# Last early steps moved to score banks, the first residual loads ahead of two row loads, three attention outputs moved to a projection bank

## The edit

The `r` chunks leave the `pj` sequence. Each is one step of three matmuls in its own score bank (0 to 3), counted by a new semaphore `last_done`; two of them come before the last step of the third unit, two behind it, and VectorE adds them in that order. The load of a weight unit into the slot of such a chunk waits for `last_done` too. In layer 1 the two row loads (`g_row`, `b_row`) come behind the first two residual loads, and these wait for the last logits, no longer for the last gated output. The attention outputs of three tiles (the last one of pair 6, tiles 0 and 1 of pair 7) go to a `pj` bank and no longer wait for the logits of the tile two ahead of them; the first `p` chunk waits until the last of them is read.

```diff
+def last_steps(layer):
+    return [c._replace(index=4 * layer + i, kind="r", k0=KT - 1, steps=1) for i, c in enumerate(sorted(EARLY[layer], key=lambda c: c.pair))]
...
-    row += [("r", o, n, o, KT - 1, 1) for o in range(2) for n in early] + [("o", 2, 1, 2, 0, KT)]
+    row += [("o", 2, 1, 2, 0, KT)]
...
+    def out_bank(layer, g):
+        aside = 0 <= g - (TILE0[layer] + (PAIRS - 1) * TILES[layer] - 1) < 3
+        return (pj[EARLY[layer][1].index % 2][:, 0:P], True) if aside else (ps_out, False)
...  SyncE, load_unit and load_out
+            if n - W_SLOTS in LAST_END:
+                sp.wait_ge(last_done, LAST_END[n - W_SLOTS])
...
             for n in range(2):
                 load_res(layer, n)
+            if layer == 1:
+                sp.wait_ge(gated, TILE0[1] + PAIRS * TILES[1])
+                for dst, src in ((g_row, "ln_g3"), (b_row, "ln_b3")):
+                    sp.dma_start(dst[:, :], bass.AP(tensor=a[src].tensor, offset=0, ap=[[0, P], [1, D]])).then_inc(rows_loaded, 16)
...
-        sp.wait_ge(gated, TILE0[1] + PAIRS * TILES[1])
-        for dst, src in ((g_row, "ln_g3"), (b_row, "ln_b3")):
-            sp.dma_start(dst[:, :], bass.AP(tensor=a[src].tensor, offset=0, ap=[[0, P], [1, D]])).then_inc(rows_loaded, 16)
         load_out(1)
...  TensorE, outputs
-            pe.wait_ge(logit_done, min(s + 6, STEP0[layer] + 2 * PAIRS * TILES[layer]))
+            out, aside = out_bank(layer, g)
+            if not aside:
+                pe.wait_ge(logit_done, min(s + 6, STEP0[layer] + 2 * PAIRS * TILES[layer]))
+            elif t == TILES[layer] - 1:
+                after(pe, pj_free[EARLY[layer][1].index % 2], EARLY[layer][1].index // 2)
...
-                    mm = pe.matmul(ps_out[r, :], v[:, tile, r], prob_t[:, g % 2, h, c, :], start=c == 0,
+                    mm = pe.matmul(out[r, :], v[:, tile, r], prob_t[:, g % 2, h, c, :], start=c == 0,
...  TensorE, attention
                 if pair == PAIRS - 1:
+                    if t == 3:
+                        pe.wait_ge(gated, g - 1)
...
+        def last_step(layer, c):
+            last_pair_there(layer, c)
+            consumed(pe, next(e for e in EARLY[layer] if (e.pair, e.n) == (c.pair, c.n)))
+            slot, w = c.unit % W_SLOTS, slice(c.k0 * P, (c.k0 + 1) * P)
+            product(bank(c.index % 4)[:, 0:c.tn], (w_hi[:, slot, w], w_lo[:, slot, w]),
+                    (u_hi[:, c.k0, c.t0:c.t0 + c.tn], u_lo[:, c.k0, c.t0:c.t0 + c.tn]), True, True).then_inc(last_done, 1)
...  TensorE, output_projection
             for c in third[1 - layer:]:
                 work(layer, [(c, 0, KT - 1)])
+            for c in LAST[layer][:2]:
+                last_step(layer, c)
             for c in third:
                 last_pair_there(layer, c)
                 work(layer, [(c, KT - 1, KT)])
+            for c in LAST[layer][2:]:
+                last_step(layer, c)
...  VectorE, gate_output, residual_sum and output_sums
-            out, y = ps_out, y_tile(layer, y_buf[layer][pair % 2], t)
+            (out, _), y = out_bank(layer, g), y_tile(layer, y_buf[layer][pair % 2], t)
...
+            if c.kind == "r":
+                dve.wait_ge(last_done, c.index + 1)
+                dve.scalar_tensor_tensor(out, bank(c.index % 4)[:, 0:c.tn], g, add, ALU.mult, ALU.add)
+                return
...
-            for c in OUTS[layer][len(EARLY[layer]):-len(AGAIN[layer])]:
+            n = len(EARLY[layer])
+            third = OUTS[layer][n:n + (2, 1)[layer]]
+            for c in LAST[layer][:2] + third + LAST[layer][2:]:
+                residual_sum(layer, c)
+            for c in OUTS[layer][n + len(third):-len(AGAIN[layer])]:
                 residual_sum(layer, c)
```

More of the change, by code:

```diff
@@ L151 @@
 EARLY = tuple([c for c in row if c.kind == "p"] for row in OUTS)
+LAST = tuple(last_steps(layer) for layer in range(2))
+LAST_END = {c.unit: c.index + 1 for row in LAST for c in row}
 AGAIN = tuple(row[-len(again):] for row, again in zip(OUTS, OUT_AGAIN))
@@ L424, in build @@
     ada_loaded, ada_done = sem("ada_loaded"), sem("ada_done")
+    last_done = sem("last_done")
     pj_done, pj_free = sem("pj_done"), [sem("pj_free0"), sem("pj_free1")]
@@ L1831, in residual_sum @@
                 add = res[:, place, span]
+            g = ada[:, 24 * layer + 16 + o, c.n // 2:c.n // 2 + 1]
+            if c.kind == "r":
+                dve.wait_ge(last_done, c.index + 1)
+                dve.scalar_tensor_tensor(out, bank(c.index % 4)[:, 0:c.tn], g, add, ALU.mult, ALU.add)
+                return
             dve.wait_ge(pj_done, c.index + 1)
-            g = ada[:, 24 * layer + 16 + o, c.n // 2:c.n // 2 + 1]
             dve.scalar_tensor_tensor(out, pj[c.index % 2][:, 0:c.tn], g, add, ALU.mult, ALU.add).then_inc(pj_free[c.index % 2], 1)
```

## The program it belongs to

```python
y = (o * jax.nn.silu(g)) @ w_out            # o: attention output, g: gate
h = layer_norm_2(DEEPNORM_ALPHA * h + gate[:, None, :] * y, ln_g[i], ln_b[i])
```

## Where the time went without the edit

| | |
|---|---|
| time, median of 3 runs | 2069.14 us (2068.91 to 2070.28) |
| profiled execution: its own time, its span | 2074.76 us, 2072.9 us |
| mean granted TensorE clock | 0.983 of full speed |
| TensorE (PE) busy | 1998.6 us (96%) |
| VectorE (DVE) busy | 1077.8 us (52%) |
| ScalarE (ACT) busy | 832.3 us (40%) |
| GpSimd (POOL) busy | 822.3 us (40%) |
| DMA, mean | 75 GB/s |

### Profiler output for the unedited kernel

The page is one execution under the profiler, slowest core; times in us unless marked ns, Lnnn a source line. Parts: engine busy times, 40 slices in busy tenths (PEclk is TensorE's granted clock), DMA queues, the critical chain, the costliest instruction groups (busy, mean ns, idle before and its releaser), DMA issues.

```text
span 2072.9 us, 36871 instructions
## 1 busy us (share of the span) xinstructions
PE 1998.6 (96%) x14882; PEld 1657.1 (80%) x14882; DVE 1077.8 (52%) x2223; ACT 832.3 (40%) x1636; POOL 822.3 (40%) x586
## 2 busy tenths in 40 slices
PE   7999999999999899999999899999999999999896
PEld 6888888888887788888888788778888888888774
DVE  5566467667754555556666623724434334334526
ACT  4100100100137366556666510744555555555401
POOL 3433333423456523212212435545435445445446
PEclk9999999999999999999999899999999999999898
DMA  4322322322232310100000323221111111112143
GB/s 158 132 101 92 111 82 92 112 92 82 81 102 83 113 34 22 34 34 34 35 22 24 132 95 110 77 92 46 47 52 52 47 46 51 51 42 87 47 142 122
DMA packets 48471, 156.01 MB, mean 75 GB/s; under 512 B 5296, under 2 KB 8240, under 8 KB 48176
## 3 DMA queue, kind: packets, MB, share of 16 engines
q1 hardware_dynamic: 47296, 152.40, 21.6%
q10 hardware_dynamic: 1008, 1.27, 0.2%
HBM read 132.94 MB, written 20.71 MB: 74 GB/s over the span
## 4 chain that ended last, share of the span: by engine, by line
PE 64%; POOL 3%; DVE 3%; issue 2%; ACT 1%; DMA 1%; DVEq 0%; SPq 0%; POOLq 0%
PE psum L851 15%; PE psum L853 14%; PE psum L852 14%; PE psum L1034 8%; PE psum L986 7%; PE psum L1002 5%; DMA w_raw<-weights_in 1%; POOL act_buf L703 1%; POOL w_lo L691 1%; PE psum L860 1%; DVE logits L1703 1%; POOL rstd L714 1%; PE psum L1012 0%; ACT logits L1292 0%; POOL act_buf L701 0%
## 5 line engine op out<-in xcount | busy, mean ns | idle before, releaser
L851 PE MATMUL psum<-u_hi,w_hi 128*128 128x512 f32 (+1 forms) x1440 | 547.1, 380 | 14.8 <-POOL w_lo L691 7.7
L689 POOL CAST w_hi<-w_raw 128x1024 fp32r<-128x1024 f32 x140 | 156.6, 1119 | 949.9 <-DMA w_raw<-weights_in 949.9
L852 PE MATMUL psum<-u_lo,w_hi 128*128 128x512 f32 (+1 forms) x1440 | 528.2, 367 | 0.0
L853 PE MATMUL psum<-u_hi,w_lo 128*128 128x512 f32 (+1 forms) x1440 | 528.1, 367 | 0.0
L691 POOL TENSOR_TENSOR w_lo<-w_raw,w_hi 128x1024 fp32r<-128x1024 f32 x140 | 350.7, 2505 | 11.2
L851 PEld LDWEIGHTS psum<-u_hi,w_hi 128*128 128x128 f32 x1440 | 274.3, 190 | 69.1 <-issue 16.3
L853 PEld LDWEIGHTS psum<-u_hi,w_lo 128*128 128x128 f32 x1440 | 274.7, 191 | 45.4
L852 PEld LDWEIGHTS psum<-u_lo,w_hi 128*128 128x128 f32 x1440 | 274.7, 191 | 39.2
L1292 ACT ACTIVATE logits<-logits,neg_max 128x640 f32<-128x640 f32 (+2 forms) x288 | 226.6, 787 | 82.3 <-DVE neg_max L1703 81.2
L1314 ACT ACTIVATE prob_t<-psum 128x320 f32<-128x320 f32 (+1 forms) x288 | 119.1, 414 | 265.3 <-PE psum L1002 265.2
L1301 ACT ACTIVATE logits<-logits,row_rec 128x640 f32<-128x640 f32 (+1 forms) x288 | 218.5, 773 | 0.0
(11 more groups left out here) (157 smaller groups left out, 3005.3 us busy)
## 6 DMA issues: line engine op xcount, KB each, us to landing
w_raw<-weights_in SPq DMA_DIRECT2D x140, 512.0 KB, 3.5
w_ada<-w_ada_in SPq DMA_DIRECT2D x48, 512.0 KB, 3.4
residual<-act_buf SPq DMA_DIRECT2D x4, 2048.0 KB, 7.6
tab<-bias_tab_in SPq DMA_DIRECT2D x16, 496.5 KB
res<-residual SPq DMA_DIRECT2D x26, 256.0 KB, 3.5
act_buf<-x_t_in SPq DMA_DIRECT2D x8, 512.0 KB, 13.5
staged<-a_y SPq DMA_DIRECT2D x6, 640.0 KB, 2.9
y_all<-staged SPq DMA_DIRECT2D x6, 640.0 KB, 10.9
```

What stands on the lines that cost most here:

```text
L689: pool.tensor_copy(w_hi[:, slot, :], w_raw[:, slot, :]).then_inc(w_hi_done, 1)
L851: pe.matmul(out, wh, xh, start=first, stop=False)
L852: pe.matmul(out, wh, xl, start=False, stop=False)
L853: return pe.matmul(out, wl, xh, start=False, stop=last)
```

## On the chip

Run time stayed within half a per cent, down by 0.25%.

| | before | changed |
|---|---|---|
| time, median of 8 runs each | 2069.22 us (2067.56 to 2070.28) | 2065.24 us (2062.40 to 2065.75) |
| ratio, 95% interval | | 0.9975 (0.9966 to 0.9985) |
| profiled execution: its own time, its span | 2074.76 us, 2072.9 us | 2065.18 us, 2063.4 us |

The account below looks back on a forecast made before the run. The prediction took TensorE (96% busy) to bound the kernel, though it waits at the change. Its terms, 4.2 + 2.35 + 1.5 = 8 us saved, gave 2061.2 us, range 2058.3 to 2065.2 us.

Parts of the forecast that it names:

- Layer 1's end: Behind layer 1's attention, four eighth steps in their own banks need 2.8 us instead of 7.0: 4.2 us saved.
- Layer 0's end: Behind layer 0's attention, six steps need about 3.15 us of matmuls instead of 5.5 us: 2.35 us saved.
- The outputs aside in layer 0: Layer 0's last pair: GpSimd's first low part, ending near 1164.5, pins the early chunks; nothing gained.
- The outputs aside in layer 1: Layer 1's last pair: outputs no longer wait for logits, 1.99 us a tile; 1.5 us of three waits reach the end.
- strongest way to slower: Ahead of both layers' early chunks: longer idle gaps, half clock for some 30 matmuls each, 12 us, 2073 us; slower 0.04.

## Afterwards

### Why the prediction was right in direction and twice too large

The changed kernel took 2065.24 us, 4.0 us less than before and 0.04 us above the range that was given, where 2061.2 us and 8 us less were forecast (2069.14 less the 8.05 us of the three terms is 2061.1). The main cause of the gain is the end of both attention layers, where TensorE no longer waits in the last steps of the early chunks: 4.5 and 2.35 us by the traces, where 4.2 and 2.35 were forecast. With the score banks and the load order alone, the attention outputs back in their old place, the kernel took 2061.19 us (2060.46 to 2063.42, 5 runs), 8.6 us less than the kernel before in the same sitting (ratio 0.9964, 0.9952 to 0.9976). So the third part of the change, the attention outputs in a projection bank, which was forecast to gain 1.5 us, lost time instead. Between that kernel and the changed one, timed in two sittings, lie 4.0 us by the medians and 2.3 us by the ratios to the kernel before (0.9964 and 0.9975, with overlapping intervals). In one sitting a kernel with the outputs aside and only the load order undone took 2066.00 us (2062.91 to 2068.04): 4.8 us more, of which the load order has 1.0 by the traces.

That the forecast of 2061.2 us is the time of the kernel without the third part is chance: it counted on that part's 1.5 us.

**Layer 1's end, forecast 4.2 us: right.** In the kernel before, the first eighth step had to wait for the third unit's sum, and that for a residual load queued behind two row loads; VectorE waited 5.66 us and TensorE 2.53 us, and 5.72 and 2.63 us when it was profiled again. In the changed kernel neither waits, and from the softmax's last reciprocal to the end of the kernel it takes 109.5 us instead of 113.9 and 114.1: 4.5 us. The load order alone, in the kernel before, gave 3.4 us of that in the trace and 2.65 us in the median (ratio 0.9987, 0.9978 to 0.9995); the score banks alone gave 3.5 us. They cure the same wait, so together they are worth 4.5 and not 6.9.

**Layer 0's end, forecast 2.35 us: right.** Behind layer 0's attention six steps, three of 512 columns and three of 256, took 5.5 us with alternating banks and 3.15 us back to back, the very sum of their matmuls. From layer 0's last reciprocal to layer 1's first, the five traced kernels with the score banks took 165.35 to 165.80 us and the three traces without them 167.86 to 168.74. The weights came in time: the next unit's split ended at 1216.55, and TensorE came to it at 1216.84 without a wait.

**The outputs aside in layer 0, forecast nothing: as forecast in the traces.** The prediction said that GpSimd's low parts pin the early chunks there. In seven of eight traces the first early chunk starts 0.1 to 0.2 us behind GpSimd's first low part, with the outputs aside or not, and where that lies depends on when the earlier pairs' outputs have landed; in the eighth, with the outputs in place, it starts 3.7 us behind it, after a tile's scores. The three parts were read as 3.3 us each, their mean; in the kernel before the first took 2.90 us and ended at 1164.11, and the chunk started at 1164.21. Over eight traces the pair took 55.3 to 59.3 us, without an order by where the outputs were. By the medians, the kernel with the outputs aside in layer 0 only is 1.6 us slower than the one with none aside (2062.75 against 2061.19 us); they are of two sittings, their runs overlap, no trace shows a cause, and whether layer 0 loses anything is open.

**The outputs aside in layer 1, forecast 1.5 us of gain: this step failed.** In the kernel before, the outputs of three tiles wait for later logits, some 2 us each; the prediction said that 1.5 us of these waits would reach the end. The wait for the logits did go, but the work behind it could not start: the next tile's scores wait until VectorE has taken the gated output, VectorE takes it behind its split of an earlier pair's output, and that split waits for GpSimd's cast. The two gated outputs that TensorE waited for came 10.1 and 18.6 us behind GpSimd's last weight cast, and in five traces with the outputs in place 10.1 to 10.2 and 17.6 or 18.6 us: no earlier. The outputs and the turned (transposed) probabilities, 2 to 3 us of work a tile, had filled that wait; done ahead of it, they left TensorE idle for 3.82 and 3.72 us in one piece, where in the kernel that has them in place and the other two parts of the change it is idle for 1.81 and 1.88 us ahead of the outputs and for 0.76 and 0.80 us behind them. Behind the two long waits the granted clock was 0.58 and 0.54, mostly the level of 1.2 GHz, and the first six early matmuls started 0.43 us apart and more instead of 0.23.

That the clock carries some 2 us of this is shown by filling the waits. With ten unused matmuls in each of the two, the clock was 0.90 in the stretch of the first ten and 1.00 behind it, layer 1's last pair of heads, from the softmax reciprocals of its first tile to those of its last, took 48.43 us instead of 50.37, and the kernel 2062.74 us instead of 2065.24. With the outputs in place in layer 1 alone it took 2062.75 us and the pair 48.62 us. So in layer 1 the outputs aside cost about 2 us by these traces and 2.5 us by the medians, and the traces show no gain from them even when the clock is held: 48.43 us against 47.70 and 48.62 in place.

Size and place are less firm than the mechanism. The intervals of these ratios (0.9970, 0.9959 to 0.9981, and 0.9970, 0.9961 to 0.9980) overlap with the changed kernel's (0.9975, 0.9966 to 0.9985). And the lower clock at layer 1's early chunks does not come from the outputs aside alone: in two traces of the kernel before, with the outputs in place, nine and three early matmuls started 0.43 us apart and more and the pair took 50.97 and 48.80 us; with the load order alone changed it was nine, and 51.06 us. The two long pairs are of executions 5.5 and 4.3 us above their kernels' medians, that of the changed kernel is of one at its median. That the outputs in place escape it more often is therefore read from the times (2061.19 and 2062.75 us in place in layer 1, 2065.24 and 2066.00 aside), not from one pair of traces.

The Trainium skill, page "TensorE: Matmul & The Clock Gate", section "What's actually happening", says of the clock that "the default state is throttled, and activity releases the throttle". The trace agrees: behind a stretch of 4.0 us in which TensorE was busy for 0.19 us the clock was 0.58, behind one of 4.5 us with 0.81 us busy it was 0.54, and 1.00 again behind 5.47 us of work; with the waits filled it was 1.00 from 1919 to 1937.

The prediction's strongest way to slower was this mechanism, denser tiles that gather the idle time into one long wait ahead of the early chunks. It was priced at 12 us, 30 matmuls at half rate in each of two layers, and slower was given a chance of 0.04; in the trace of the changed kernel it was the scores and six early matmuls in layer 1, about 2 us.

Sum by the traces, an estimate, as the loss is counted against the filled kernel: 4.5 and 2.35 us gained, 2 us lost, 4.85 us; by the medians 4.0.

### What to carry to other kernels

Before a wait is taken away, read what the engine waits for next: if that is pinned by another chain, here GpSimd's casts and VectorE's splits, the work done earlier only moves the idle time, and if the clock then falls ahead of a dense stretch of matmuls, that stretch pays, here at 0.43 us a matmul instead of 0.23. Two cures of the same wait are not to be added: at the end of layer 1 the score banks alone gave 3.5 us, the load order alone 3.4, and both 4.5. A median of a few runs hides part of a gain when an execution's last pairs vary by 2 to 4 us, so compare stretches over several traces, and see how far each traced execution lies from its kernel's median.

### What was not expected of the hardware

- One kernel's executions differ by what happens in the last pairs: the kernel before took 2065.53 to 2074.78 us in 23 runs, and its two traces differ by 4.0 us in layer 0's last pair and by 2.2 us in layer 1's, with all else within 0.7 us a stretch. In layer 0 the first early chunk follows the landing of the earlier outputs, in layer 1 the stretches at the lower clock fall elsewhere: nine early matmuls start 0.43 us apart and more in one, three in the other.
- The clock fell in the kernel with the outputs in place and the other two parts kept too, 0.64 from 1915 to 1919 and 0.62 from 1923 to 1927.5, after waits of 1.96 and 1.81 us and of 0.76 and 1.88 us; in the kernel with the filling matmuls it was 0.68 from 1911 to 1915, ahead of them, after waits of 0.80 and 0.42 us. In the kernel with the outputs in place it cost less, since in its trace the early chunks came behind these stretches, at 1.00 (in a line stand the stretch, its length, the busy time of PE, PEld, DVE, ACT and POOL, then the clock):

```profile
1915.00:1919.00 4.00, 3.21 (x33) 2.75 (x33) 2.16 (x5) 3.17 (x7) 3.92 (x5) 0.64 1.02 415
...
1923.00:1927.50 4.50, 3.58 (x33) 3.02 (x33) 3.59 (x8) 2.80 (x5) 4.50 (x4) 0.62 0.00 0
1927.50:1933.00 5.50, 5.46 (x37) 4.45 (x37) 3.88 (x10) 3.73 (x7) 5.34 (x6) 1.00 0.00 0
```

- GpSimd's first addition of a bias tile takes 0.94 us, and 1.91 us beside VectorE's split, here in the timeline of the changed kernel:

```profile
1913.87 0.94 POOL L815 TENSOR_TENSOR bias<-tab,col_mask 128x384 f32<-128x384 f32 x1
...
1917.64 1.91 POOL L815 TENSOR_TENSOR bias<-tab,col_mask 128x384 f32<-128x384 f32 x1
```

The Trainium skill, page "SBUF — State Buffer", section "Who interferes with whom", says that a VectorE instruction with two inputs in SBUF contends with a GpSimd instruction that reads SBUF. The trace agrees: the split reads two, it took 2.02 us from 1916.73, and the addition that it overlaps for 1.1 us took twice as long as the one before; GpSimd's durations are rough.
